# Second feed-forward: 16 of 22 chunks of the first projection as seven half-size products

**Trace summary.** The page is one execution under the profiler, slowest core; times in us unless marked ns, Lnnn a source line. Parts: engine busy times, 40 slices in busy tenths (PEclk is TensorE's granted clock), DMA queues, the critical chain, the costliest instruction groups (busy, mean ns, idle before and its releaser), DMA issues.

```text
span 1680.7 us, 20208 instructions
## 1 busy us (share of the span) xinstructions
PE 1640.0 (98%) x7941; PEld 1333.0 (79%) x7941; DVE 919.1 (55%) x1262; ACT 632.4 (38%) x816; POOL 92.6 (6%) x130
## 2 busy tenths in 40 slices
PE   8999999999999999999999999999999999999997
PEld 3588777878887888888888789977768888888885
DVE  5665686677667654444444574145766544444323
ACT  2352458432233343333332533146653332223221
POOL 0100000111010000000000100003420000000000
PEclk9899999999999999999999999999999999999998
DMA  9432101755444233332234221224442333332331
GB/s 320 129 119 80 44 26 51 226 164 179 160 150 151 64 102 85 101 101 77 86 103 131 86 76 52 76 65 96 97 127 75 101 100 101 100 90 66 92 104 51
DMA packets 227365, 176.71 MB, mean 105 GB/s; under 512 B 15812, under 2 KB 213316, under 8 KB 227270
## 3 DMA queue, kind: packets, MB, share of 16 engines
q1 hardware_dynamic: 220662, 151.23, 30.9%
q0 software_dynamic: 6608, 24.19, 4.4%
HBM read 166.84 MB, written 2.13 MB: 101 GB/s over the span
## 4 chain that ended last, share of the span: by engine, by line
PE 83%; DVE 9%; ACT 4%; issue 1%; SPq 1%; DMA 1%; DVEq 0%; POOLq 0%; POOL 0%; ACTq 0%
PE PS L477 23%; PE PS L479 23%; PE PS L478 23%; PE PS L2393 2%; PE PS L486 1%; DVE WL L92 1%; DVE T L92 1%; DMA MODW<-in_w_mod 1%; PE PS L498 1%; PE PS L500 1%; PE PS L499 1%; SPq L2682 1%; PE PS L649 1%; ACT WH L88 1%; DVE SUMS L111 1%
## 5 line engine op out<-in xcount | busy, mean ns | idle before, releaser
L477 PE MATMUL PS<-XH,WH 128*128 128x512 f32 (+2 forms) x1264 | 481.1, 381 | 3.2 <-DVE WL L92 1.1
L478 PE MATMUL PS<-XL,WH 128*128 128x512 f32 (+2 forms) x1264 | 476.8, 377 | 0.0
L479 PE MATMUL PS<-XH,WL 128*128 128x512 f32 (+2 forms) x1264 | 476.8, 377 | 0.0
L92 DVE TENSOR_TENSOR WL<-WS,WH 128x2048 fp32r<-128x2048 f32 (+3 forms) x131 | 272.8, 2083 | 209.4 <-ACT WH L88 206.6
L477 PEld LDWEIGHTS PS<-XH,WH 128*128 128x128 f32 (+1 forms) x1264 | 236.0, 187 | 48.9 <-DVE WL L92 2.0
L479 PEld LDWEIGHTS PS<-XH,WL 128*128 128x128 f32 (+1 forms) x1264 | 235.9, 187 | 44.8
L478 PEld LDWEIGHTS PS<-XL,WH 128*128 128x128 f32 (+1 forms) x1264 | 236.0, 187 | 43.2 <-issue 0.7
L88 ACT ACTIVATE WH<-WS 128x2048 fp32r<-128x2048 f32 (+3 forms) x131 | 229.1, 1749 | 76.2 <-PE PS L479 46.7
L477 PE MATMUL PS<-HH,WH 128*128 128x512 f32 x352 | 137.2, 390 | 0.2 <-DVE WL L92 0.2
L478 PE MATMUL PS<-HL,WH 128*128 128x512 f32 x352 | 136.9, 389 | 0.0
L479 PE MATMUL PS<-HH,WL 128*128 128x512 f32 x352 | 136.9, 389 | 0.0
(11 more groups left out here) (373 smaller groups left out, 2294.7 us busy)
## 6 DMA issues: line engine op xcount, KB each, us to landing
WS<-in_w_in SPq DMA_DIRECT2D x24, 1024.0 KB, 5.4
WS<-in_ffn_w_up SPq DMA_DIRECT2D x44, 512.0 KB, 4.9
WS<-in_ffn_w_in SPq DMA_DIRECT2D x44, 512.0 KB, 4.8
MSRC<-in_w_mod POOLq DMA_DIRECT2D x32, 512.0 KB, 4.9
WS<-in_fox_w_in SPq DMA_DIRECT2D x16, 1024.0 KB, 5.6
WS<-in_ffn_w_down SPq DMA_DIRECT2D x16, 704.0 KB, 4.5
WS<-in_ffn_w_out SPq DMA_DIRECT2D x16, 704.0 KB, 4.5
MODW<-in_w_mod SPq DMA_DIRECT2D x8, 1024.0 KB, 11.7
```

The source lines that it names most:

```text
L92: self.e.tensor_tensor(o, a, b, op).then_inc(*self.done.to(*key))
L477: e.matmul(o, lh, rh, start=first and i == 0, stop=False)
L478: e.matmul(o, lh, rl, start=False, stop=False)
L479: ins = e.matmul(o, ll, rh, start=False, stop=last and i == n - 1)
```

**Timings so far.**

| | before |
|---|---|
| timed runs | 1677.31, 1680.96, 1684.79 us |
| profiled execution, its span | 1680.7 us |
| TensorE busy, matmul | 1640.0 us, 98% |
| VectorE, ScalarE, GpSimd busy | 919.1, 632.4, 92.6 us |
| out2, 1259 to 1303 us: TensorE, VectorE busy of 44.0 | 43.94, 29.16 us |
| first projection, 1320 to 1533 us: TensorE, VectorE, ScalarE, GpSimd busy of 213.0 | 213.00, 99.55, 63.66, 0.00 us; granted clock 1.00 |
| second projection, 1548 to 1665 us: TensorE, VectorE busy of 117.0 | 117.00, 34.03 us; granted clock 1.00 |

**Reference program.**

```python
def rms_norm(x, gain):
    xf = x.astype(jnp.float32)
    y = xf * lax.rsqrt(jnp.mean(xf * xf, axis=-1, keepdims=True) + EPS)
    return (y * gain.astype(jnp.float32)).astype(x.dtype)

def swiglu(h, w_in, w_out):                       # w_in: 1024 x (2 * 2816), w_out: 2816 x 1024
    gate, up = jnp.split(h @ w_in, 2, axis=-1)
    return ((jax.nn.silu(gate) * up) @ w_out).astype(h.dtype)

...
        h = h + swiglu(rms_norm(h, ffn_norm[i]), ffn_w_in[i], ffn_w_out[i])
    h = rms_norm(h, final_norm)
    return h[:, N_META:]
```

**Change tried.** The two halves of a chunk, gate and up, and the two halves of the 8 input blocks form a 2 by 2 block matrix of weights; the inputs form 2 by 2 blocks of 4 input blocks and 256 tokens. In 16 of the 22 chunks the product of the two is formed from seven products of half size (the Strassen-Winograd form), each 4 x 3 matmuls of 128x256. The sums of input blocks (TS) are made once, on VectorE, during the stage before. The sums of weight blocks (SA, SB) are made for each chunk on GpSimd. Seven units of weights take the place of four, so 3584 instead of 2048 elements of each partition are split for a chunk. The outputs are summed from the products on VectorE. Chunks 0, 4, 8, 13, 17 and 21 stay plain. The up output is no longer scaled by the norm's inverse root; the second projection's output is, once for each of its 8 blocks. The buffers for sums lie where X and part of HH and HL lay, so X (2 MB) and 8 blocks each of HH and HL (4 MB together) go out to DRAM and come back.

```diff
+    TSH, TSL = (zone(n, [128, 4, 4, 256], F32R, k) for n, k in (("TSH", 28), ("TSL", 72)))
+    TS = zone("TS", [128, 4, 4, 256], F32, 60)
+    SA = zone("SA", [128, 4, 512], F32, 52)
+    SB = zone("SB", [128, 4, 512], F32, 88)
+    UG = zone("UG", [128, 2, 512], F32, 96)
+    PC = zone("PC", [128, 3, 256], F32, 100)
+    XPARK = nc.dram_tensor("xpark", (128, 8 * L), F32, kind="Internal").ap()
+    HPARK = [nc.dram_tensor(f"hpark{i}", (128, 8 * L), F32, kind="Internal").ap() for i in range(2)]
...
-    chunks += [pairs(u_in, f) for f in range(22)]
+    chunks += [blocks(u_in, f) for f in range(22)]
...
+    UNIT_OF = {1: (0, 0), 6: (1, 0), 5: (1, 1), 7: (2, 0), 3: (2, 1), 4: (3, 1), 2: (3, 0)}
+    PLACE_OF = {1: (0, 0), 6: (0, 256), 5: (1, 0), 7: (1, 256), 3: (2, 0), 4: (2, 256), 2: (3, 0)}
+    SEVEN = [f for f in range(22) if f not in (0, 4, 8, 13, 17, 21)]
+    def seven(f):
+        return f in SEVEN
+    def unit(w, f, b):
+        p1 = place(UP2 + 1)
+        if b == 0:
+            return w[:, p1, 1536:2048] if SEVEN.index(f) % 2 else w[:, p1, 0:512]
+        return (w[:, p1, 512:1536], w[:, 1 - p1, 0:1024], w[:, 1 - p1, 1024:2048])[b - 1]
+    def sums_of(f):
+        return SA if f == 1 else SB
+    def unit_source(f, b):
+        st = stage(UP2 + f)
+        if not seven(f):
+            return st[:, 1024 * b - 1024:1024 * b]
+        if b == 0:
+            return st[:, 0:512]
+        if b == 3:
+            return st.rearrange("p (x n) -> p x n", x=2)[:, :, 512:1024]
+        return sums_of(f)[:, 2 * b - 2:2 * b, :].rearrange("p x n -> p (x n)")
+    def unit_cells(w, f, b):
+        u = unit(w, f, b)
+        return u.rearrange("p (x n) -> p x n", x=2) if b == 3 else u
...
+    def unit_free(f, b):
+        if f == 1:
+            return "w", (UP2 - 1 if b < 2 else UP2)
+        if b == 0:
+            s = SEVEN.index(f)
+            return ("up2", SEVEN[s - 2], 1) if s > 1 else ("w", UP2 - 1)
+        if b == 3:
+            return "up2", SEVEN[SEVEN.index(f) - 1], 2
+        return "up2", f - 1, (5, 3)[b - 1] if seven(f - 1) else b
+    def hi_unit(a, f, b):
+        if not seven(f) or b in (0, 3):
+            a.e.wait_ge(ws_in[slot(UP2 + f)], arrived[UP2 + f])
+        else:
+            a.e.wait_ge(*pool.at("up2_s", f, b))
+        a.e.wait_ge(*pe.at(*unit_free(f, b)))
+        a.act(unit_cells(WH, f, b), unit_source(f, b), ACT.Copy, key=("up2_wh", f, b))
+    def lo_unit(v, f, b):
+        v.e.wait_ge(*acts.at("up2_wh", f, b))
+        v.tt(unit_cells(WL, f, b), unit_source(f, b), unit_cells(WH, f, b).bitcast(F32), ALU.subtract,
+             key=("up2_wl", f, b))
+        if b == (3 if seven(f) else 2):
+            dve.name("wl", UP2 + f)
+    def sums_pool(g, f, b):
+        st = stage(UP2 + f).rearrange("p (a n) -> p a n", a=4)
+        S = sums_of(f)
+        if b == 1:
+            g.e.wait_ge(ws_in[slot(UP2 + f)], arrived[UP2 + f])
+        if f == 2 and b == 1:
+            g.e.wait_ge(*landed("x_out"))
+        if f > 1:
+            g.e.wait_ge(*dve.at("up2_wl", SEVEN[SEVEN.index(f) - 1], b))
+        if b == 1:
+            g.tt(S[:, 1, :], st[:, 2, :], st[:, 3, :], ALU.add)
+            g.tt(S[:, 0, :], S[:, 1, :], st[:, 0, :], ALU.subtract, key=("up2_s", f, 1))
+        else:
+            g.tt(S[:, 2, :], st[:, 2, :], st[:, 0, :], ALU.subtract)
+            g.tt(S[:, 3, :], st[:, 1, :], S[:, 0, :], ALU.subtract, key=("up2_s", f, 2))
+    def rows_of(p):
+        if p in (4, 6, 5, 7):
+            x = (4, 6, 5, 7).index(p)
+            return TSH[:, x, :, :], TSL[:, x, :, :]
+        k0, c = {1: (0, 0), 2: (4, 0), 3: (4, 256)}[p]
+        return XHT[:, k0:k0 + 4, c:c + 256], XLT[:, k0:k0 + 4, c:c + 256]
+    def part_bank(f, p, n=256):
+        b, off = PLACE_OF[p]
+        return bank(((0, 1, 2, 3), (6, 4, 5, 7))[f % 2][b], n, off=off)
+    def whole_bank(f, m):
...
+    def part_pe(e, f, p):
+        b, x = UNIT_OF[p]
+        wh, wl = (unit(w, f, b)[:, 512 * x:512 * x + 512] for w in (WH, WL))
+        rh, rl = rows_of(p)
+        tm = [(wh[:, 128 * k:128 * k + 128], wl[:, 128 * k:128 * k + 128], rh[:, k, :], rl[:, k, :]) for k in range(4)]
+        prod(e, part_bank(f, p), tm, ("up2", f, p))
...
+    def up2_pe(e):
+        w, wl = (t[:, place(UP2), :].rearrange("p (x k n) -> p x k n", x=2, k=8) for t in (WH, WL))
+        e.wait_ge(*dve.at("wl", UP2))
+        tm = [terms(w[:, m], wl[:, m], 0) for m in range(2)]
+        prod_by_rows(e, [whole_bank(0, 0), whole_bank(0, 1)], tm, lambda k: dve.at("norm4", "lo", k), ("up2", 0, 2))
+        e.wait_ge(*dve.at("norm4", "sum", 7))
+        pe.name("w", UP2)
+        sums_pe(e, "norm4", T[2], L, True, True, ("norm4", "sums"), step=1)
+        for f in range(1, 22):
+            if not seven(f):
+                for m in range(2):
+                    e.wait_ge(*dve.at("up2_wl", f, m + 1))
+                    if m == 0:
+                        e.wait_ge(*dve.at("up2_done", f - 2))
+                    whole_pe(e, f, m)
+                pe.name("w", UP2 + f)
+                continue
+            e.wait_ge(*dve.at("up2_wl", f, 0))
+            if f > 2:
+                e.wait_ge(*dve.at("up2_done", f - 2))
+            part_pe(e, f, 1)
+            e.wait_ge(*dve.at("up2_wl", f, 1))
+            if f == 1:
+                e.wait_ge(*dve.at("t_lo", 3))
+            part_pe(e, f, 6)
+            if f == 2:
+                e.wait_ge(*dve.at("up2_done", 0))
+            part_pe(e, f, 5)
+            e.wait_ge(*dve.at("up2_wl", f, 2))
+            part_pe(e, f, 7)
+            if f == 1:
+                spread_pe(e, "norm4", L)
+            part_pe(e, f, 3)
+            e.wait_ge(*dve.at("up2_wl", f, 3))
+            if f == 1:
+                e.wait_ge(*dve.at("t_fourth"))
+            part_pe(e, f, 4)
+            part_pe(e, f, 2)
+            pe.name("w", UP2 + f)
...
+    def up2_silu_act(a, f):
+        a.e.wait_ge(*dve.at("up2_first", f))
+        a.act(up2_tile(f), up2_tile(f), ACT.Silu, key=("up2_silu", f))
...
+        a.e.wait_ge(*dve.at("t_fourth_full"))
+        a.act(TSH[:, 0, :, :], TS[:, 3, :, :], ACT.Copy, key=("t_fourth_hi",))
+        for f in range(1, 22):
+            if seven(f):
+                if f > 1 and not seven(f - 1):
+                    hi_unit(a, f, 2)
+                hi_unit(a, f, 3)
+                if f > 1:
+                    up2_silu_act(a, f - 1)
+                if seven(f + 1):
+                    hi_unit(a, f + 1, 0)
+                up2_copy_act(a, f)
+                hi_unit(a, f + 1, 1)
+                if f == 1:
+                    a.e.wait_ge(*pe.at("norm4", "spread"))
+                    a.act(RST[:, 0:L], bank(3), ACT.Copy, key=("norm4", "inverse"))
+                    up2_silu_act(a, 0)
+                up2_hi_act(a, f - 1)
+                hi_unit(a, f + 1, 2)
+            else:
+                up2_silu_act(a, f - 1)
+                if f < 21:
+                    hi_unit(a, f + 1, 0)
+                up2_hi_act(a, f - 1)
+                if f < 21:
+                    hi_unit(a, f + 1, 1)
+                else:
+                    hi_chunk(a, DN2)
+        up2_silu_act(a, 21)
+        up2_hi_act(a, 21)
...
+    def up2_second_dve(v, f):
+        v.e.wait_ge(*acts.at("up2_copy", f))
+        if f == 1:
+            v.e.wait_ge(*landed("x_out"))
+        v.tt(PC[:, 0, :], part_bank(f, 6), first_copy(f), ALU.add)
+    def up2_third_dve(v, f):
+        v.e.wait_ge(*pe.at("up2", f, 7))
+        v.tt(PC[:, 1:3, :], part_bank(f, 5, 512).rearrange("p (x n) -> p x n", x=2),
+             PC[:, 0, :].unsqueeze(1).broadcast_to([128, 2, 256]), ALU.add)
+        v.tt(UG[:, 1, 256:512], part_bank(f, 5), PC[:, 2, :], ALU.add)
+    def up2_first_dve(v, f):
+        e = v.e
+        if not seven(f):
+            e.wait_ge(*pe.at("up2", f, 2))
+            if f == 0:
+                e.wait_ge(*acts.at("norm4", "inverse"))
+            v.tt(up2_tile(f), whole_bank(f, 1), RST[:, 0:L], ALU.mult, key=("up2_first", f))
+            return
+        e.wait_ge(*pe.at("up2", f, 4))
+        v.tt(UG[:, :, :].rearrange("p x n -> p (x n)")[:, 256:768], part_bank(f, 3, 512),
+             PC[:, 1:3, :].rearrange("p x n -> p (x n)"), ALU.add)
+        v.tt(up2_tile(f), UG[:, 1, :], RST[:, 0:L], ALU.mult, key=("up2_first", f))
+        e.wait_ge(*pe.at("up2", f, 2))
+        v.tt(UG[:, 0, 0:256], part_bank(f, 2), first_copy(f), ALU.add, key=("up2_done", f))
+    def up2_times_dve(v, f):
+        v.e.wait_ge(*acts.at("up2_silu", f))
+        v.tt(up2_tile(f), up2_tile(f), UG[:, 0, :] if seven(f) else whole_bank(f, 0), ALU.mult, key=("up2_times", f))
+        if not seven(f):
+            dve.name("up2_done", f)
+    def up2_lo_dve(v, f):
+        v.e.wait_ge(*acts.at("up2_hi", f))
+        v.tt(HL[:, home(f), :], up2_tile(f), HH[:, home(f), :].bitcast(F32), ALU.subtract, key=("up2", "lo", f))
...
+    def up2_dve(v):
+        e = v.e
+        lo_unit(v, 1, 0)
+        lo_unit(v, 1, 1)
```

(209 more changed lines are left out.)

**After the run.** The edit cost 0.6% of the run time.

The changed kernel takes 1689.2 us (median of 6 runs, 1686.36 to 1694.76) where the kernel before takes 1680.5 us (6 runs): ratio 1.006, 95% interval 1.0035 to 1.0084. It is slower: by 8.7 us between the medians, by about 10 us by the ratio. The profiled execution has a span of 1693.0 us.

A forecast was written before the change was run, and what follows sets the result against it. The prediction took TensorE to bound the second feed-forward: 15.6 us saved on its products less about 6 us of losses at head, down-projection and tail, net about 9.5 us, gave 1671 us, range 1662 to 1682.

The forecast's parts named there:

- The saving on TensorE: In the second feed-forward's 16 seven-product chunks: 9.9 us each instead of 10.9, so about 15.6 us saved.
- VectorE just keeps up: In a seven-product chunk: VectorE needs 9.1 of the 9.9 us, and plain chunks let it catch up.
- strongest way to the other side: VectorE, with GpSimd's sums on the same memory, needs 11.5 us a seven-product chunk; kernel about 1691 us; slower given 0.15.
- Slower: Whole kernel: the outcome slower than before, beyond half a per cent, chance 0.15; faster had 0.55, within half a per cent 0.30.
- The head: Ahead of chunk 1: it waits for input sums, weight sums and the norm's diagonal, a loss of 3 us.
- The parked values on their way back: At the down-projection: 4 MB return in about 16 us against some 14 before use, a loss of 2 to 3 us.
- The extra multiply at the end: At the kernel's tail: one more multiply, a loss of 0.7 us.

**Why the prediction was wrong.**

The main cause: the weight sums on GpSimd hold up VectorE, and VectorE's split weights are what TensorE then waits for. With all weight sums left out and nothing else changed, the kernel took 1672.0 us, 0.3% below the kernel before; with them 1689.2, 0.6% above it. The sums are worth 17 us by the medians and 15 us by the two ratios; in the traces the way from the end of the stage before to the second projection is 250.4 us with them, 233.1 without, and was 241.4 before the change.

Point by point, in the terms of the prediction's sum:

- The saving on TensorE, forecast at 15.6 us (each of 16 chunks 1.0 us shorter), was 13.3: a seven-product chunk takes 84 x 0.120 = 10.08 us and a plain one 10.91, and 16 x 0.83 = 13.3. The mechanism was right and the size a little large, because the earlier 256-wide products it was read from stood 0.118 us apart. With seven-product chunks in 11 places only, a plain one between them, TensorE waited nowhere once chunk 1 had begun, and each seven-product chunk took 10.08 us, so this saving is real.
- "VectorE just keeps up" is the step that failed. VectorE was estimated to have 9.1 us of work in a 9.9 us chunk, with GpSimd's additions beside it at no cost. The work alone was right: with the weight sums of chunks 3 to 20 left out the operations of one chunk add up to 9.2 us by the timeline. Left out were the gaps of about 0.1 us between one operation and the next, which make the period 10.22 us, and GpSimd: a VectorE operation with both inputs in SBUF that starts during an addition of GpSimd is held until about the addition's end (2.13 us for 1.23, 1.08 for 0.69). That makes the period 11.90 us beside TensorE's 10.08. In runs of three and four such chunks VectorE falls behind, and TensorE waits for split weights in the second chunk of a run and after. Without those sums chunks 1 to 21 took 219.8 us instead of 231.8: 12.0 us lost there, nearly the whole saving.
- The prediction named this danger as its strongest way to the other side: VectorE, with GpSimd's sums on the same memory, at 11.5 us a chunk and the kernel at 1691 us; 11.9 us and 1689.2 us came out. It gave no working for these two figures, so that they came so near is in part luck. "Slower" was given 0.15. The rows it worked from could not settle it: GpSimd is idle in this stage of the kernel before. But another stage of that kernel's trace could. There two subtractions of 528 elements with both inputs in SBUF take 1.51 us together, and 2.41 us where a GpSimd operation that reads two SBUF tiles runs beside them. With these rows, shown here, and a VectorE budget without slack, the slower outcome was the likelier case.

```profile
1149.02 1.51 DVE L92 TENSOR_TENSOR KLH<-KT,KHZ 64x528 fp32r<-64x528 f32 x2
...
1187.84 2.41 DVE L92 TENSOR_TENSOR KLH<-KT,KHZ 64x528 fp32r<-64x528 f32 x2
...
1187.85 1.83 POOL L92 TENSOR_TENSOR QO<-QT,QHZ 64x512 fp32r<-64x512 f32 x1
```

- The head, the delay of chunk 1 by its sums, forecast at 3 us, was mis-sized too. It was 6.7 us up to chunk 1 (which started 18.6 us after the last matmul of the stage before, 11.9 before the change), and another 4.0 us in the first chunks (219.8 against 16 x 10.08 + 5 x 10.91 = 215.8, where the later sums were left out); about half of the 4.0 us is a slower clock behind the wait, shown in the last section. Without any weight sums the head was 14.9 us, so 3.7 us of it are the same hold-up: five VectorE operations ahead of chunk 1 that ran beside GpSimd's first sums took 7.5 us together, and 3.7 without them. Without the input sums, but with GpSimd at work, the head was 13.5 us, and the chunks gave 1.6 us of that back.
- The parked values on their way back, forecast at 2 to 3 us, cost nothing: both 2 MB transfers were in 12.9 us after issue, within the 14 us ahead of their use, where the prediction had taken about 16 us for both (twice the 8.9 us of one transfer before the change, which it went by, would be 17.8). The second projection is 120.4 us from first to last matmul, as before.
- The extra multiply at the end, forecast at 0.7 us, showed as 0.7 (136.0 us from the second projection's first matmul to the end, 135.3 before).

The measured terms from the traces: -13.3 for the products, 12.0 + 4.0 for what the chunks lost, 6.7 for the head, 0.7 for the end, and 0.4 us that the first chunks of before had lost too and that is taken off: 9.7 us. The medians are 8.7 us apart, and the ratio of 1.006 is 10.1 us.

The Trainium skill, page "SBUF — State Buffer", section "Who interferes with whom", says that a VectorE instruction with two SBUF inputs and a GpSimd instruction that reads SBUF contend, because the second input comes through a read interface that the two engines share, and that this sharing is an exclusive lock. The trace agrees: an operation that started with 1.04 us of an addition left took 0.90 us longer, one with 0.53 us left took 0.39 us longer, and those that read PSUM kept their 0.69 us.

**What to carry to other kernels.**

Work given to GpSimd "beside" a VectorE stream of SBUF-to-SBUF operations is paid for by VectorE too: four additions of 128x512 a chunk lengthened its period from 10.22 to 11.90 us here, by 1.68 us. When a change trades TensorE time for VectorE time, add the gaps between dependent operations (1.0 us in eleven steps here) to the sum of their lengths, and where that leaves no slack, expect the engine to become the limit. A plain chunk behind every expensive one lets VectorE catch up, but then fewer chunks save: the alternating kernel only came out even with the one before (1.0009).

**What the runs showed of the hardware that was not expected.**

The hold-up is not a slower rate. In the kernel before, with additions put beside it, two operations of 0.69 us took 1.09 and 1.01 us, and a longer one of 2.29 us, with additions all around it, was not lengthened at all; the addition that began behind it took 3.23 us instead of 1.29. In the changed kernel, from 1345 to 1545 us, 40 VectorE operations with both inputs in SBUF began when an addition had more than 0.13 us left, and each ran longer by that rest less 0.14 to 0.15 us. The other 73 kept their length, and so did the 39 that read PSUM and began beside an addition.

A wait can cost TensorE more than its length. After the 4.85 us wait ahead of chunk 1, TensorE's first product ran at a granted clock of 0.50, the 1.2 GHz level; the view of the changed kernel by stretch, columns as above:

```profile
1320.30:1325.10 4.80, 0.03 (x1) 0.00 (x0) 4.59 (x3) 3.09 (x4) 4.12 (x3) 0.75 0.60 242
1325.20:1327.90 2.70, 2.70 (x12) 2.70 (x13) 2.43 (x4) 2.49 (x3) 0.00 (x0) 0.50 1.07 297
```

Its 12 matmuls took 2.73 us where 12 take 1.44 elsewhere, 1.3 us on top of the wait. The granted clock stayed at 0.50 until 1329.4 us, and the 20 matmuls up to there took 4.41 us where 20 take 2.40, so about 2.0 us in all. The shorter waits of the later chunks, at most 1.0 us each, did not do this: from 1330 to 1545 us the granted clock was 1.00.
